# One core: a quarter of a fill product behind each head group's step of the delta rule, in place of half a product behind both groups' steps

**Profiler page.** One profiled execution on the slowest core, in us unless ns is written; L12 is line 12 of the kernel. 1 busy time (PEld: TensorE's weight loads), 2 busy tenths in 40 slices (PEclk: granted clock), 3 DMA queues, 4 the chain that ended last, 5 costly groups with the idle time before them and its releaser, 6 DMA issues.

```text
span 1295.6 us, 29768 instructions
## 1 busy us (share of the span) xinstructions
PE 1268.8 (98%) x12998; PEld 1155.6 (89%) x12998; DVE 970.0 (75%) x1523; ACT 745.4 (58%) x1007; POOL 28.1 (2%) x65
## 2 busy tenths in 40 slices
PE   7999999999999999999999999999999999999998
PEld 7999998899899999998988769888889998988887
DVE  5877776657678888887867987999788675896543
ACT  6767353555664656554555247777336884778431
POOL 0000000000000000000000000000000000000000
PEclk9999999999999999999999999999999999999999
DMA  8453344537375556654431236588874432665552
GB/s 312 167 187 131 133 166 164 199 129 267 145 261 208 218 205 223 220 203 163 141 149 71 99 125 235 195 323 321 301 292 160 163 131 98 230 258 201 193 191 66
DMA packets 34946, 247.51 MB, mean 191 GB/s; under 512 B 3904, under 2 KB 3904, under 8 KB 5504
## 3 DMA queue, kind: packets, MB, share of 16 engines
q1 hardware_dynamic: 29104, 204.96, 43.1%
q0 software_dynamic: 5712, 40.63, 8.6%
HBM read 244.53 MB, written 1.05 MB: 190 GB/s over the span
## 4 chain that ended last, share of the span: by engine, by line
PE 86%; DVE 7%; ACT 4%; issue 2%; DMA 1%; SPq 0%; DVEq 0%; ACTq 0%
PE PS L508 17%; PE PS L424 10%; PE PS L425 9%; PE PS L426 9%; PE PS L509 9%; PE PS L525 5%; DVE WL L612 3%; ACT WH L599 2%; PE PS L440 2%; PE PS L442 2%; PE PS L441 2%; PE PS L1069 2%; PE PS L507 1%; PE PS L1001 1%; PE PS L553 1%
## 5 line engine op out<-in xcount | busy, mean ns | idle before, releaser
L612 DVE TENSOR_TENSOR WL<-RAW,WH 128x2048 fp32r<-128x2048 f32 x169 | 386.6, 2289 | 111.2 <-ACT WH L599 107.7
L599 ACT ACTIVATE WH<-RAW 128x2048 fp32r<-128x2048 f32 x169 | 322.6, 1909 | 150.6 <-PE PS L509 66.3
L424 PE MATMUL PS<-XW,WH 128*128 128x256 f32 x976 | 286.9, 294 | 2.9 <-issue 2.8
L426 PE MATMUL PS<-XW,WL 128*128 128x256 f32 x976 | 277.9, 285 | 0.2 <-issue 0.2
L425 PE MATMUL PS<-XW,WH 128*128 128x256 f32 x976 | 277.9, 285 | 0.0
L424 PEld LDWEIGHTS PS<-XW,WH 128*128 128x128 f32 x976 | 188.7, 193 | 4.8 <-issue 1.4
L425 PEld LDWEIGHTS PS<-XW,WH 128*128 128x128 f32 x976 | 189.2, 194 | 3.0 <-issue 2.9
L426 PEld LDWEIGHTS PS<-XW,WL 128*128 128x128 f32 x976 | 188.9, 193 | 0.0
L508 PE MATMUL PS<-XW,WH 128*128 128x512 f32 x392 | 141.0, 398 | 0.2
L508 PE MATMUL PS<-YW,WH 128*128 128x512 f32 x368 | 129.9, 395 | 0.0
L305 DVE SCALAR_TENSOR_TENSOR BIG<-BIG,C 128x256 f32<-128x256 f32 (+2 forms) x232 | 102.9, 503 | 15.5 <-ACT BIG L1432 7.4
(11 more groups left out here) (421 smaller groups left out, 2469.6 us busy)
## 6 DMA issues: line engine op xcount, KB each, us to landing
RAW<-wst SPq DMA_DIRECT2D x191, 1024.0 KB, 4.8
BIG<-wad POOLq DMA_DIRECT2D x38, 1024.0 KB, 5.2
X<-xT SPq DMA_DIRECT2D x2, 512.0 KB, 4.9
RAW<-wst SPq DMA_DIRECT2D x2, 512.0 KB, 6.5
outT<-X SPq DMA_DIRECT2D x4, 256.0 KB, 4.3
K<-cst SPq DMA_DIRECT2D x1, 608.0 KB
CB<-crow SPq DMA_DIRECT2D x1, 512.0 KB
BIG<-pT POOLq DMA_DIRECT2D x2, 256.0 KB, 4.3
```

Source lines behind the costliest of these rows:

```text
L424: pe.matmul(o, h, hl[0][:, k0 + k, :], start=(k == 0), stop=False)
L426: t = pe.matmul(o, l, hl[0][:, k0 + k, :], start=False, stop=(k == 7))
L599: ac.activation(WH[p % NS][:, :], RAW[u % NR][:, :], ACT.Copy).then_inc(S.hi.tick(p), 1)
L612: ve.tensor_tensor(WL[p % NS][:, :], RAW[u % NR][:, :], WH[p % NS][:, :].bitcast(f32), ALU.subtract).then_inc(S.lo.tick(p), 1)
```

**Old kernel.**

| | before |
|---|---|
| time, median of 3 runs | 1296.45 us (1296.43 to 1300.65) |
| the profiled execution: its time / its span | 1297.39 us / 1295.6 us |
| TensorE busy | 1268.8 us (98%) |
| VectorE busy | 970.0 us (75%) |
| ScalarE busy | 745.4 us (58%) |
| TensorE's granted clock, mean | 0.995 |

**Reference program.**

```python
def conv_gdn_mixer(x, w_in, conv_a_w, conv_b_w, a_log, dt_bias, gdn_norm_g, w_out):
    proj = x @ w_in
    h_a, c_a, b_a, z_a, qkv, z_b, beta_raw, a_raw = jnp.split(proj, cuts, axis=-1)
    y_a = b_a * causal_depthwise_conv(c_a * h_a, conv_a_w) * jax.nn.silu(z_a)
    qkv = jax.nn.silu(causal_depthwise_conv(qkv, conv_b_w))
    ...
    o = gated_delta_rule(q, k, v, g, beta)
    o = rms_norm(o, gdn_norm_g) * jax.nn.silu(z_b.reshape(bsz, s, h, GDN_HEAD_DIM))
    y = jnp.concatenate([y_a, o.reshape(bsz, s, wg)], axis=-1)
    return y @ w_out

def gated_delta_rule(q, k, v, g, beta):
    ...
    sol = lax.linalg.triangular_solve(low + jnp.eye(c, dtype=jnp.float32), rhs,
                                      left_side=True, lower=True, unit_diagonal=True)
    ...
```

**Change tried.**

`pe_fill` yields after a quarter of a product (4 of the 8 blocks of one half) and not after a half. TensorE alone goes by a new `pe_weave`: eight quarters first, then behind each group's step one quarter, and two where only one group is left. ScalarE and VectorE keep `weave`.

```diff
--- before.py
+++ after.py
@@ -633,6 +633,18 @@
                     if next(x, "end") == "end":
                         groups.remove(x)
                 next(filler, None)
+
+        def pe_weave(pe, groups, filler):
+            for _ in range(8):
+                next(filler, None)
+            while groups:
+                n = len(groups)
+                for x in list(groups):
+                    if next(x, "end") == "end":
+                        groups.remove(x)
+                    next(filler, None)
+                    if n == 1:
+                        next(filler, None)
 
         FILL = [(w, j) for j in range(8) for w in ("a1", "a2")] + LAST_FILL
 
@@ -732,14 +744,30 @@
                 t = tr(pe, PS[3][:, 16 + c * 8:24 + c * 8], lnb[:, tok(c)])
             t.then_inc(S.gate.pe.tick("t"), 1)
 
+        def quarter(pe, key, n, ks):
+            p, b = where[key], bank_of[key]
+            wh, wl = (w[p % NS][:, :].rearrange("p (k n) -> p k n", k=8) for w in (WH, WL))
+            xh, xl = YHL if key[0] == "oa" else XHL
+            if n == 0 and ks[0] == 0:
+                pe.wait_ge(*S.lo(p))
+                vacate(pe, b, key)
+            o = PS[b][:, n * T:(n + 1) * T]
+            for k in ks:
+                if key == ("oa", 0) and n == 0:
+                    pe.wait_ge(*S.al("ya", k // 2))
+                h, l = wh[:, k, n * 128:(n + 1) * 128], wl[:, k, n * 128:(n + 1) * 128]
+                pe.matmul(o, h, xh[:, k, :], start=(k == 0), stop=False)
+                pe.matmul(o, h, xl[:, k, :], start=False, stop=False)
+                t = pe.matmul(o, l, xh[:, k, :], start=False, stop=(k == 7))
+            if ks[-1] == 7:
+                t.then_inc(S.mm.tick(key, n), 1)
+
         def pe_fill(pe):
             for key in FILL:
                 for n in range(2):
-                    if key[0] == "oa":
-                        half(pe, key, YHL, 0, n, (lambda k: pe.wait_ge(*S.al("ya", k // 2))) if key[1] == 0 else None)
-                    else:
-                        half(pe, key, XHL, 0, n)
-                    yield
+                    for ks in (range(4), range(4, 8)):
+                        quarter(pe, key, n, ks)
+                        yield
 
         def pe_group(pe, g):
             b0, b1, b2 = GB[g]
@@ -1210,7 +1238,7 @@
                 if n == 7:
                     pe_gates2(pe)
             beside = pe_fill(pe)
-            weave([pe_group(pe, 0), pe_group(pe, 1)], beside)
+            pe_weave(pe, [pe_group(pe, 0), pe_group(pe, 1)], beside)
             for _ in beside:
                 pass
             stagger(pe, [("ob", 0), ("ob", 1)], YHL, 8, (4,), lambda k: pe.wait_ge(*S.al("zb", k // 2)))
```

**Estimate beforehand.** The prediction took TensorE to be the limit where group steps and fill interleave. From 1296.45 us it added 4 for passages and took off 1 for waits recovered: 1299.5 us, range 1293 to 1306.

**Outcome.** New time over old: 1.0047, so close to no change.

| | before | after |
|---|---|---|
| time, median of 5 runs | 1297.01 us (1296.43 to 1300.65) | 1303.04 us (1302.15 to 1306.71) |
| ratio, 95% interval | | 1.0047 (1.0028 to 1.0065) |
| the profiled execution: time / span | 1297.39 / 1295.6 us | 1303.04 / 1301.3 us |
| TensorE busy | 1268.8 us | 1272.7 us |
| VectorE / ScalarE busy | 970.0 / 745.4 us | 970.8 / 746.1 us |

The changed kernel is 6.0 us slower. Of the 5.7 us between the two spans, 4.0 lie in the stage itself: from the first group step to the first product behind the stage it is 205.3 us before (98.5 to 303.8) and 209.3 us after (99.3 to 308.6).

The account below looks back on a forecast made before the run.

Parts of the forecast that it names:

- The ceiling on the gain: TensorE's interleaved stage, 135 to 300 us: 6.4 us idle, 4.3 of it "issue", so at most near 2 us to gain.
- The passages: TensorE going from fill to group and back once more per round: 35 times 0.07 to 0.16 us, taken as 4 us lost.
- the premise that two group steps back to back pay almost nothing: On TensorE, two group steps without fill between them were taken to cost almost nothing, against 0.16 or 0.07 us per passage.
- The waits: TensorE's waiting for VectorE or ScalarE in the stage, 2.1 us before: 1 us of it was to be recovered.
- a slower end: VectorE and ScalarE filler about 2 us later delays group 0's eviction, 0.4 us in a dozen rounds: 1305 us; clearly slower 0.28.
- a loss of 3 us in the stage: In TensorE's interleaved stage: 4 us lost on added passages less 1 us of waits recovered.

**Why the prediction was right, and what in it was off.**

The main cause: cutting each round's fill into two stretches adds changes of tile size on TensorE, which bounds the stage, between fill matmuls of 128x128 and group steps of 32x32 or 64x64. A round (from one step of group 0 to its next) without a wait or a slow clock grew by 0.22 to 0.33 us where the split adds two such changes, and by nothing where it adds none. Over the stage the passages between fill and group steps rose from 7.6 to 13.3 us, and 0.6 us of that came back in the group steps: 5.1 us net.

With each half cut into 3 and 21 matmuls, in place of 12 and 12, the passages stayed at 13.5 us, TensorE's waits for VectorE and ScalarE went down to 0.4 us, from 2.1 before the change and 4.4 with it, and the kernel still took 1303.69 us, ratio 1.0050 (1.0036 to 1.0064), as against 1303.04 us and 1.0047 for the change. Runs with the same mean granted clock say the same: at 0.993 the kernel before took 1298.21 to 1299.11 us, the change 1303.61, and the cut into 3 and 21 matmuls 1302.81 to 1304.01.

- The ceiling on the gain held. The prediction said that at most about 2 us of waits could be won in the stage, since TensorE idled only 6.4 us there and 4.3 of that was "issue", time in which it waited for nothing that the profile shows. No run beat the kernel before.
- The passages were the right term, and two errors in it nearly cancel. The prediction charged 35 added passages, between 0.07 us each (2.5 us, beside large steps) and 0.16 us each (5.6 us), and took 4; net they measured 5.1. The price was too low: it came from a pace rounded to 0.12 us, and at the 0.1185 us of the trace the same stretches give 0.11 and 0.20. The count was too high, by the premise that two group steps back to back pay almost nothing. In 14 of the 35 rounds the steps hold 128x128 matmuls; there the two steps back to back already paid what the split costs elsewhere, and the round did not grow. The 18 rounds of 32x32 or 64x64 steps alone paid about 0.27 us each. That the sum came so near is partly luck.
- The waits went the other way. The prediction set 1 us of waits recovered; they grew by 2.3 us, from 2.1 to 4.4. The mechanism is the one it named for a slower end: the fillers keep their place behind both groups and so delay group 0's next eviction. It struck four times, each time ahead of a step of group 0, for 0.4 to 1.6 us, not a dozen times for 0.4. The longest of the four, on VectorE in the kernel after:

```profile
161.52 2.29 DVE L612 TENSOR_TENSOR WL<-RAW,WH 128x2048 fp32r<-128x2048 f32 x1 [2.25 <-ACT WH L599]
163.73 1.22 DVE L604 CUSTOM_DVE_ANT_0 RAW<-RAW,CB 128x1024 f32<-128x1024 f32 x1
...
164.88 1.22 DVE L604 CUSTOM_DVE_ANT_0 RAW<-RAW,CB 128x1024 f32<-128x1024 f32 x1
...
166.02 0.69 DVE L1992 TENSOR_TENSOR BIG<-BIG 128x512 f32<-128x512 f32 x1
167.41 0.69 DVE L1994 TENSOR_TENSOR YW<-BIG,YW 128x512 fp32r<-128x512 f32 x1 [0.69 <-ACT YW L1343]
168.02 0.75 DVE L2152 TENSOR_TENSOR BIG<-BIG,PS 128x256 f32<-128x256 f32 x2
```

  The split (L612), the two reductions (L604) and the branch A work (L1992, L1994) fill the time from 161.5 to 168.1 us without a gap over 0.7 us, and only then does the eviction (L2152) run that TensorE's next group 0 step awaits: that step starts at 168.48, after 1.57 us idle. Before, the same split began at 159.99 us and the same eviction at 166.48.
- What gave some back was in neither term: "issue" fell by 1.9 us and the slow clock by 1.5. One stretch of it, in the kernel after (each row a window of time: PE, PEld, VectorE, ScalarE and POOL busy, the granted clock, DMA share, GB/s):

```profile
215.00:217.00 2.00, 2.00 (x15) 1.96 (x12) 1.88 (x2) 0.00 (x0) 0.00 (x0) 0.72 0.03 8
217.00:220.00 3.00, 3.00 (x43) 2.52 (x42) 3.00 (x6) 1.67 (x3) 0.00 (x0) 0.50 0.33 98
```

  It lies behind an "issue" pause of 2.4 us that ends at 214.84 us: the granted clock falls to 0.72 and then to 0.50 (the lower level, 1.2 GHz), and is back at 1.00 (2.4 GHz) from 224 us on. In the kernel before, three stretches ran at 0.66 to 0.72 (106 to 112, 216 to 221, 244 to 249 us), each some 1.4 us dear; ahead of the first of them TensorE had no pause. With three matmuls between the groups, "issue" and slow clock came to 9.7 us, after the change to 5.2; in the profiled executions that makes up for the 4.0 us less waiting of that kernel.

  The traces show what the "issue" pauses go with. In the seven kernels profiled here there are 20 of them in the stage, and each ends 2.2 to 2.5 us after the start of a 16 KB transfer on the DMA queue that the profile lists as "instruction" (in the kernel after it starts at 212.41 us). Most of these transfers bring no pause. So TensorE most likely waits there for its next instructions; no run was made to test it.

Summed, the stage lost 5.7 us on passages and 2.3 on waits, won 1.9 on "issue" and 1.5 on the clock, and 0.6 in the rest of the group steps: 4.0 us in all. The prediction was a loss of 3 us in the stage; the kernel lost 6.0, of which 1.7 us of the difference between the two spans lie outside the stage, where the instructions are the same: a wait of 1.0 us for VectorE near 17 us, a lower granted clock near 785 us, and smaller differences. That the stage's total came near the forecast is luck in part too: the waits were 3.3 us worse than it said, and 3.4 us came back on "issue" and the clock, which it had left out of its sum.

The place of the fill matters too, once it moves far enough: with a whole half behind group 0's step and none behind group 1's, the passages stayed at 7.7 us and the waits rose to 14.7 us, for 1311.84 us. And moving the fillers of VectorE and ScalarE in between the groups, with the change in place, raised the waits to 16.6 us and the time to 1319.88 us. So the change's waits are real, but a small part.

**What to carry to other kernels.**

Where TensorE bounds a stage and matmuls of two tile sizes share it, count the changes of tile size that an order brings, and keep them few: here each added one cost some 0.13 us, and a split that only moved changes about cost nothing. Idle time in the trace does not show this price, since it hides under the tail of the records. Read it from the distance between starts, against the pace inside a stretch, and over a whole round, since an edge can be paid in the next step. Before spreading work to fill waits, add up the waits: here there were 2.1 us to win against 35 added stretches.

**What the runs showed of the hardware.**

- A stretch of 128x128 fill matmuls (256 columns) beside steps of 32x32 matmuls takes 0.19 to 0.22 us over its own pace for its two edges, whether it has 3, 12 or 24 matmuls; beside steps of 128x128 matmuls with 128 columns about 0.1 us.
- Over a whole round, two added changes between 128x128 and 32x32 or 64x64 matmuls cost 0.22 to 0.33 us, one added change 0.19 us in the one round that shows it clean, and none where only the place of the changes moved.
- Four 32x32 matmuls through one tile of the array added 0.15 to 0.26 us behind most steps of 32x32 matmuls. Sixteen over four tiles take 0.34 us (0.68 for the step of both groups), where sixteen in line would take 0.6 to 1.0 us, an estimate from the four: the tiles work side by side.
- All 20 "issue" pauses of TensorE in the stage, of 0.2 to 2.8 us in seven traces, end 2.2 to 2.5 us after a 16 KB transfer on the "instruction" queue starts. They came to 2.4 us after the change and to 5.3 us with almost the same order of matmuls; whether that is the kernel's or the execution's, one profile of each cannot tell.
